# Layer-norm squares, weight pieces and the order of a head's end in a one-core hybrid encoder step

## The edit

Three edits. In a tail, the squares of blocks 1 and 3 go to two places in SBUF, those of blocks 0 and 2 stay in the PSUM bank: only block 2's square waits, for the addition of block 0's. POOL's `pool_chunk` is four instructions of 128x256. At a head's end the outputs are scaled in two instructions of 128x640, each with a signal of its own, and PE's five transposes of a half wait for that half; in GDN the two `new_stream` additions move up, the first ahead of L2072, the second between it and the reciprocal. (The signal `on` then counts two per head.)

```diff
@@ helpers of the tails
+        def square_of(s, j):
+            return view(4 * TOK + j // 2 * HALF, HALF) if j % 2 else msc[:, 2 + s, 0:HALF]
...
@@ act_tail, square(s, j)
-                act.wait_ge(sqs_ready.sem, sqs_ready.at(L, 3 + 4 * s + j))
-                act.activation(msc[:, 2 + s, 0:HALF], x[:, 4 + j, in_half(s)], ACT.Square)\
+                act.wait_ge(sqs_ready.sem, sqs_ready.at(L, (4 if j == 2 else 3) + 4 * s))
+                act.activation(square_of(s, j), x[:, 4 + j, in_half(s)], ACT.Square)\
...
@@ dve_tail, add_square(s, j)
-                dve.tensor_tensor(zsqs[:, in_half(s)], zsqs[:, in_half(s)], msc[:, 2 + s, 0:HALF], ALU.add)\
+                dve.tensor_tensor(zsqs[:, in_half(s)], zsqs[:, in_half(s)], square_of(s, j), ALU.add)\
...
@@ pool_chunk
-            pool.tensor_tensor(lo_slot(c), by_k(raw[:, c % 2, :]), hi_slot(c).bitcast(F32), ALU.subtract)\
-                .then_inc(lo_ready.sem, lo_ready.by)
+            for k in range(0, KT, 2):
+                ins = pool.tensor_tensor(lo_slot(c)[:, k:k + 2, :], by_k(raw[:, c % 2, :])[:, k:k + 2, :],
+                                         hi_slot(c)[:, k:k + 2, :].bitcast(F32), ALU.subtract)
+            ins.then_inc(lo_ready.sem, lo_ready.by)
...
@@ pe_gla, a head's last transposes (pe_gdn likewise, with its own signals)
-                pe.wait_ge(gla["on"].sem, gla["on"].at(h))
                 pe.wait_ge(gla["s_new"].sem, gla["s_new"].at(h, 1))
                 for d in range(2):
+                    pe.wait_ge(gla["on"].sem, gla["on"].at(h, d))
...
@@ dve_gla
-                dve.tensor_tensor(a_o, a_o, bc(a_std, 2 * P), ALU.mult).then_inc(gla["on"].sem, gla["on"].by)
+                for d in range(2):
+                    part = a_o[:, :, d * P:(d + 1) * P]
+                    dve.tensor_tensor(part, part, bc(a_std, P), ALU.mult).then_inc(gla["on"].sem, gla["on"].by)
...
@@ dve_gdn
                 outputs(PT)
+                new_stream(0)
                 dve.wait_ge(gdn["osq"].sem, gdn["osq"].at(s, NU - 1))
                 dve.tensor_scalar(d_os, d_os, 1.0 / P, RMS_EPS, ALU.mult, ALU.add).then_inc(gdn["oss"].sem, gdn["oss"].by)
+                new_stream(1)
                 dve.wait_ge(gdn["ostd"].sem, gdn["ostd"].at(s))
                 dve.reciprocal(d_ors, d_ors).then_inc(gdn["ors"].sem, gdn["ors"].by)
                 dve.wait_ge(gdn["ors"].sem, gdn["ors"].at(s))
-                flat_o = d_o.rearrange("p t v n -> p (t v) n")
-                dve.tensor_tensor(flat_o, flat_o, bc(d_ors, P), ALU.mult).then_inc(gdn["on"].sem, gdn["on"].by)
-                new_stream(0)
-                new_stream(1)
+                for v in range(2):
+                    part = d_o[:, :, v, :]
+                    dve.tensor_tensor(part, part, bc(d_ors.rearrange("p (t v) -> p t v", v=2)[:, :, v], P), ALU.mult)\
+                       .then_inc(gdn["on"].sem, gdn["on"].by)
                 for v in range(2):
                     gate_outputs(v)
```

More of the change, by code:

```diff
@@ L930, in build @@
             s_zero=1, u_mm=NCK, o_mm=NCK, state=NCK, o=TT, qm=1, vx=1, su_mm=1, s_dec=1, s_new=2,
-            sq=1, ss=1, std=1, rs=1, on=1, og_mm=2, og=2, split=2, mid=1).items()}
+            sq=1, ss=1, std=1, rs=1, on=2, og_mm=2, og=2, split=2, mid=1).items()}
         a_pad = Signal("gla_params_padded")
@@ L1329, in build @@
             s_zero=1, ks_mm=PT, km=1, f_mm=1, w=TT, a=TT, ke=TT, tw_mm=TT, vn=TT, o_mm=TT, o=TT, su_mm=PT, state=PT,
-            vx=1, ssu_mm=1, s_dec=2, s_new=2, osq=NU, oss=1, ostd=1, ors=1, on=1, og_mm=2, og=2, split=2).items()}
+            vx=1, ssu_mm=1, s_dec=2, s_new=2, osq=NU, oss=1, ostd=1, ors=1, on=2, og_mm=2, og=2, split=2).items()}
         d_param = Signal("gdn_params_loaded", by=16)
@@ L1611, in body @@
                 parts(44, 48)
-                pe.wait_ge(gdn["on"].sem, gdn["on"].at(s))
                 pe.wait_ge(gdn["s_new"].sem, gdn["s_new"].at(s, 1))
                 for v in range(2):
+                    pe.wait_ge(gdn["on"].sem, gdn["on"].at(s, v))
                     for t in range(TT):
```

## The program it belongs to

```
for layer i in 0, 1:          # a = (2*DEPTH)**0.25
    x = LN(a*x + 0.5*FFN1(x))            # FFN(x) = (silu(x Wg) * (x Wu)) Wd, inner width 2816
    x = LN(a*x + Mixer_i(x))             # layer 0: gated linear attention (GLA), 4 heads
    x = LN(a*x + 0.5*FFN2(x))            # layer 1: gated delta rule (GDN), 8 key heads x 2 value heads
```

## Baseline

| | us |
|---|---|
| median of 3 runs | 3094.04 |
| lowest, highest | 3091.8, 3094.66 |
| the profiled execution's own time | 3090.81 |
| its span, first to last instruction | 3089.0 |
| mean granted TensorE clock | 0.988 of full |

### Profiler output for the unedited kernel

One profiled execution on the slowest core, in us unless ns is written; L12 is line 12 of the kernel. 1 busy time (PEld: TensorE's weight loads), 2 busy tenths in 40 slices (PEclk: granted clock), 3 DMA queues, 4 the chain that ended last, 5 costly groups with the idle time before them and its releaser, 6 DMA issues.

```text
span 3089.0 us, 61340 instructions
## 1 busy us (share of the span) xinstructions
PE 2984.2 (97%) x25186; PEld 2843.7 (92%) x25186; DVE 1127.4 (36%) x2012; ACT 981.1 (32%) x1849; POOL 1208.0 (39%) x1388
## 2 busy tenths in 40 slices
PE   8999998999999999999999989999999979999997
PEld 8999997887999999999999988888988869999997
DVE  3111134334611111521111466777277656111115
ACT  2111126333421111421111365454355544111113
POOL 4444443222544444544444442222322205444442
PEclk9999999999999999999999999999999989999999
DMA  4222221222222222222222212221222212222222
GB/s 137 76 74 77 82 89 55 71 84 79 75 69 76 76 82 76 76 76 75 76 78 74 88 35 72 66 71 60 74 72 65 70 40 75 76 76 75 81 71 87
DMA packets 63469, 230.56 MB, mean 75 GB/s; under 512 B 8385, under 2 KB 12353, under 8 KB 59906
## 3 DMA queue, kind: packets, MB, share of 16 engines
q1 hardware_dynamic: 58050, 200.27, 20.1%
q10 hardware_dynamic: 5184, 26.74, 2.5%
HBM read 209.76 MB, written 17.22 MB: 73 GB/s over the span
## 4 chain that ended last, share of the span: by engine, by line
PE 68%; issue 21%; POOL 6%; DVE 3%; ACT 2%; POOLq 0%; ACTq 0%; DVEq 0%
PE gem L264 55%; POOL wl L322 6%; PE gem L775 5%; PE gem L473 4%; DVE work L639 1%; DVE msc L656 1%; PE msc L1015 1%; PE msc L1023 1%; PE msc L823 0%; ACT xh L528 0%; PE gem L823 0%; ACT x L533 0%; DVE work L662 0%; POOL xl L729 0%; DVE x L614 0%
## 5 line engine op out<-in xcount | busy, mean ns | idle before, releaser
L322 POOL TENSOR_TENSOR wl<-raw,wh 128x256 fp32r<-128x256 f32 x1248 | 996.9, 829 | 1642.8 <-ACT wh L292 1631.2
L292 ACT CAST wh<-raw 128x1024 fp32r<-128x1024 f32 x302 | 317.0, 1050 | 1356.7 <-PE gem L264 1337.7
L264 PE MATMUL gem<-xh,wh 128*128 128x320 f32 x2592 | 590.6, 309 | 0.7 <-POOL wl L322 0.7
L264 PE MATMUL gem<-xl,wh 128*128 128x320 f32 x2592 | 590.5, 309 | 0.0
L264 PE MATMUL gem<-xh,wl 128*128 128x320 f32 x2592 | 590.5, 309 | 0.0
L264 PEld LDWEIGHTS gem<-xh,wh 128*128 128x128 f32 x2592 | 433.3, 188 | 0.9 <-issue 0.9
L264 PEld LDWEIGHTS gem<-xl,wh 128*128 128x128 f32 x2592 | 433.3, 188 | 0.0
L264 PEld LDWEIGHTS gem<-xh,wl 128*128 128x128 f32 x2592 | 433.3, 188 | 0.0
L393 DVE TENSOR_TENSOR work<-work,gem 128x640 f32<-128x640 f32 x85 | 69.8, 821 | 964.4 <-PE gem L264 936.7
L775 PE MATMUL gem<-xh,wh 128*128 128x320 f32 x1056 | 271.0, 338 | 9.0 <-DVE xh L2143 9.0
L264 PE MATMUL gem<-hh,wh 128*128 128x320 f32 x1216 | 277.2, 309 | 0.2 <-DVE hl L1254 0.2
(11 more groups left out here) (321 smaller groups left out, 4008.6 us busy)
## 6 DMA issues: line engine op xcount, KB each, us to landing
raw<-wstream SPq DMA_DIRECT2D x368, 512.0 KB, 3.4
work<-gdn_s ACTq DMA_DIRECT2D x8, 1024.0 KB, 5.0
gdn_s_out<-work ACTq DMA_DIRECT2D x8, 1024.0 KB, 4.5
work<-gla_s ACTq DMA_DIRECT2D x4, 1024.0 KB, 5.0
gla_s_out<-work ACTq DMA_DIRECT2D x4, 1024.0 KB, 3.9
x<-x_in SPq DMA_DIRECT2D x2, 1280.0 KB, 8.0
y_out<-x SPq DMA_DIRECT2D x16, 160.0 KB, 1.8
gdn_p_out<-work ACTq DMA_DIRECT2D x8, 128.0 KB, 4.8
```

The source lines that it names most:

```text
L264: mm = pe.matmul(gem[:, par, s, 0:HALF], w, r[:, k, s * HALF:(s + 1) * HALF], start=(k == 0 and n == 0), stop=(k == kts - 1 and n == 2))
L292: act.copy(wh[:, par, :], raw[:, par, :]).then_inc(hi_ready.sem, hi_ready.by)
L322: ins = pool.tensor_tensor(wl[:, par, q], raw[:, par, q], wh[:, par, q].bitcast(F32), ALU.subtract)
```

## A guess before measuring

The prediction took PE, busy 97% of the span, as the bound. Its terms +10.6 - 6.15 - 4.0 - 0.6 = -0.15 gave 3093.9 us, own range 3088.5 to 3099.5, wide range 3081 to 3105.

## Measured

New time over old: 1.0022, so close to no change.

| | before | after |
|---|---|---|
| median of 13 runs each, us | 3092.70 | 3099.97 |
| lowest, highest | 3090.91, 3097.89 | 3096.17, 3105.27 |
| the profiled execution's own time | 3090.81 | 3105.27 |
| mean granted TensorE clock in it | 0.988 | 0.983 |

The ratio is 1.0022, interval 1.0014 to 1.0030: 6.8 us slower (7.3 between the medians), against a forecast of no change. The time lies above the forecast's own range (3088.5 to 3099.5) and inside the wide one (3081 to 3105); a loss of more than 6.2 us had been given a chance of 0.28. The profiled execution of after is 5.3 us above its own median; a long stretch of low clock away from anything the change touches (0.53 from 2343 to 2361) is in it, so the places are compared one by one and not by the span.

The account below looks back on a forecast made before the run.

Parts of the forecast that it names:

- GDN's ends: At the GDN heads' ends, late cast and POOL pieces delay PE: 6 x 1.48, seventh 0, last +1.7, together +10.6 us.
- Tails: In the tails, fewer waits for squares: -3.0 at mixer borders, -2.1 at feed-forward borders, -1.05 last tail; -6.15 us.
- Clock at the mixer borders: At the two borders into a mixer, less PE idle time keeps the granted clock up: -4.0 us, bounds 0 and -4.
- GLA: At GLA's end, half a scaling instead of a whole stands before PE's first transposes: -0.6 us, between 0 and -1.
- I take it that the clock stays: -4.0: At the two mixer borders, 1.5 us less idle keeps full clock, saving half the slow stretches' busy time, (5.18 + 3.00) / 2.
- the last head's +1.7: At the last GDN head, POOL's pieces, already waited for 0.51 us, come 1.61 later, with a little contention: +1.7 us.
- rival A: Behind the GDN heads' new idle time the granted clock falls: 11.9 us at seven heads, 3105.8 us; chance 0.16.
- One sign: At a GDN head's end, PE's L1616 (now L1623) would hardly wait for its first half; 0.45 us before.
- the convolution rows: POOL's four pieces beside three DVE instructions took 4.48 us, alone 2.80: 0.56 more each, used to forecast 3.92.
- B: At GDN heads' ends, no late weights, only L1616 waits go: -3.8 instead of +10.6, 3079.5 us; chance 0.13.
- C: At GDN heads' ends, the cast is late but POOL isn't hindered: 3.8 instead of 10.6, 3087.1 us; chance 0.15.
- D: Tails gain 1 instead of 6.15 as additions block with POOL's xl; mixer-border clock still falls (4.0): 3103.0 us; chance 0.12.

Follow-up runs that it names:

- e2_root_first: The changed kernel with the scale and shift of the sums ahead of both state additions, halves still behind them: 3086.49 us, 0.9987 of the kernel before.
- e8_cast_first: The changed kernel with the cast of the next head's first chunk ahead of the root in ScalarE's order: 3085.46 us, 0.9986 of the kernel before.
- e4_gdn_only: The kernel before with the GDN head's end alone (scaling halves and new order): 3104.48 us, ratio 1.0047.
- e12_fill: Old GDN order, squares, both kinds of halves, border chunks in one instruction, plus unread matmuls at mixer borders: 3081.50 us, 0.9970 of the kernel before.

## Review

### Why the prediction was wrong

**The sum, term by term.** GDN's ends: +10.6 forecast, +14.3 alone. Tails -6.15 forecast, -6.5 alone. Clock at the mixer borders: -4.0 forecast, nothing over the tails' term. GLA -0.6 forecast, -0.4 in median alone, not told from zero. 14.3 - 6.5 - 0.4 = +7.4, against the +7.3 between the medians. Each of these times is good to some 3 or 4 us only; the rows below say where the two misses lie.

**The step that failed** is "I take it that the clock stays: -4.0". It was wrong in three ways.

First, the change did not shorten the large wait for xh. The two matmuls that wait for xh stand 4.31 apart before (491.51, 495.82) and after (489.95, 494.26): the earlier sums moved the whole of ScalarE's and PE's chain by 1.56, and what shrank were waits ahead of it. In e2_root_first and e8_cast_first, where the clock was still full ahead of the large wait, it is 2.17 as before; the 1.83 here is what is left when PE comes to it at half the clock.

Second, the prediction let the clock fall "after" the waits of 0.73 and 2.17. In the trace of before it was 1.00 until 494.0, and the large wait lasts from 493.65 to 495.82, so most of that wait lies behind the fall; after the change the fall is at 490.2 and the wait begins at 492.43. Ahead of the fall PE had been busy 8.73 of 12 us before (482 to 494) and 6.37 of 8 after (482 to 490), with waits of 0.26 to 0.76, most of them for xl. The clock fell all the same, for 11 us where it was 7. That length says little about the change: from 485 to 503 the mean clock was 0.81 before, 0.72 after, 0.91 in e8_cast_first with the same tails and 0.91 in e4_gdn_only with the old ones. A second stretch, behind the border into GDN, cost 1.5 us where the forecast had a gain; nine of the fourteen traces have it, among them eight of the ten with squares in SBUF, and the runs do not show what decides.

Third, where a run did keep the clock at 1.00 (e12_fill), the borders gave back 0.31 and 0.73 us at most, not 2 to 2.5 each: half of the busy time at the lower clock is no price where PE waits for another engine behind it. I had taken the cost from PE's busy time alone and not asked what was late next, POOL's xl and at the other border DVE. (By the same rule the sum should have been 5.2: the second stretch before lasted 7 us with 5.17 busy, of which 3.00 was counted.) Where nothing else was late behind PE the price does hold, as in the 13.54 and 15.09 us above.

**The second miss** is a size, the last head's +1.7. Its cast starts 2555.02 - 2550.35 = 4.67 after L1615's start, where it was 2542.16 - 2539.13 = 3.03 in the trace of before: 1.64 later, as worked out; but POOL's pieces meet the splits (3.68 instead of 2.80), PE resumes 9.61 instead of 7.10 after L1615's start, 2.5 later, and the lower clock follows for some 8 us (0.57). The three traces with that unbroken 3.44 us of idle (e4_gdn_only and e8_cast_first besides) have a slow stretch there, no other has. From L1615 at this head to the end of the span it is 554.7 us in e4_gdn_only and 549.9 before: +4.8 where +1.7 stood. With 9.0 at the first six heads (forecast 8.9) and 0.3 at the seventh (forecast 0) that is 14.1, the +14.3 of its time. The fall of the clock behind the long wait is what rival A feared; at the other heads (0.61, behind two short waits) it did not appear.

**What held.** At the six heads cast 1.61 later (1.63), pieces 3.92 (3.98), tile +1.48 (+1.55 at head 1, 1.50 in the mean). One sign did not come: PE's wait for the first half at L1623 stayed (0.49; 0.45 before at L1616), which cost nothing, as POOL's weight came later still. The Trainium skill's rule of the blocking (page "SBUF — State Buffer", "Who interferes with whom"), taken for a full price of 1.85 a head, comes out as +1.55: two of POOL's four pieces took 1.31 instead of 0.74, 0.57 more each as by the convolution rows, and the halves took 2.68 for two instead of 1.56. At the border between the feed-forward phases POOL's two chunks took 5.72 in eight pieces instead of 4.79, +0.93 (forecast +0.8). Rivals B and C fall: the cast was late and POOL was hindered. Of D the clock came true and the tails did not: the squares' gain is there, though one addition from SBUF took 1.17 us instead of 0.49 beside POOL's xl at three of the five borders (480, 1296, 1767).

**Left open:** what brings the short second stretch of low clock behind the mixer borders; and the long one at 2343 of the profiled run (e2_root_first has one like it, 0.55 from 2333 to 2352), which no edit was made to explain.

### What to carry to other kernels

Before moving an instruction ahead of another, list what hangs on the other one in all engines' orders: here 0.2 us of scaling held a cast, the cast a weight, and the weight the bound engine. Price a low clock, as any stall, only up to the next thing that is late; where another engine sets the end, a faster TensorE waits. And look when the clock fell: a wait that comes behind the fall did not cause it. A change of several parts should be timed part by part: this one held -7 and +14.

### What the runs showed of the hardware beside that

Contention between VectorE and POOL costs both sides. In e2_root_first the two halves took 2.53 instead of 1.56 and POOL's pieces 3.42 instead of 2.80, while `new_stream`, with one operand in PSUM, took 2.35 for two next to POOL, and 1.22 for one in the changed kernel while POOL stood still. The page "SBUF — State Buffer" of the Trainium skill, "Who interferes with whom", puts the line between one and two SBUF inputs; these rows agree.

Idle time at a border and the clock behind it can be parted from each other: twenty-three matmuls of 192 columns that nobody reads, between 487 and 494, kept the clock at 1.00 from 491 to 498, at no cost in time and with no gain. The stretch behind it, from 507 to 511, stayed low with and without them (0.53 and 0.60), with PE busy 4.00 of 4 us in the rows; what set it off there the runs do not show.
